# Four of seven norms computed in two halves, latent tokens ahead of context tokens

**Profile.** The page is one execution under the profiler, slowest core; times in us unless marked ns, Lnnn a source line. Parts: engine busy times, 40 slices in busy tenths (PEclk is TensorE's granted clock), DMA queues, the critical chain, the costliest instruction groups (busy, mean ns, idle before and its releaser), DMA issues.

```text
span 2302.2 us, 29466 instructions
## 1 busy us (share of the span) xinstructions
PE 2208.1 (96%) x11848; PEld 1874.8 (81%) x11848; DVE 1308.3 (57%) x2164; ACT 844.6 (37%) x1420; POOL 68.4 (3%) x75
## 2 busy tenths in 40 slices
PE   6999999998999999999999999999999989998998
PEld 3887788777888887788888878877878878998998
DVE  5768774655562334556766455565547554555554
ACT  4322223444463223432222342222235454445443
POOL 0000001000000000100000100000010000000000
PEclk9999999999999999999999999999999997998999
DMA  7545544320112222333444324455432221544453
GB/s 276 205 151 188 201 151 138 114 74 30 58 63 79 98 97 75 110 128 137 176 158 158 121 92 137 140 202 192 143 121 108 67 65 55 202 153 164 169 197 123
DMA packets 72983, 306.11 MB, mean 133 GB/s; under 512 B 7440, under 2 KB 13328, under 8 KB 56848
## 3 DMA queue, kind: packets, MB, share of 16 engines
q1 hardware_dynamic: 53984, 236.95, 30.1%
q10 hardware_dynamic: 18864, 67.29, 8.2%
HBM read 298.97 MB, written 5.24 MB: 132 GB/s over the span
## 4 chain that ended last, share of the span: by engine, by line
PE 70%; DVE 3%; ACT 1%; issue 1%; DMA 1%; DVEq 0%; ACTq 0%
PE ps L514 21%; PE ps L515 20%; PE ps L516 20%; PE ps L885 1%; PE ps L759 1%; PE ps L576 1%; PE ps L550 0%; PE ps L925 0%; PE ps L737 0%; PE ps L934 0%; PE ps L874 0%; PE ps L936 0%; PE ps L767 0%; PE ps L739 0%; PE ps L740 0%
## 5 line engine op out<-in xcount | busy, mean ns | idle before, releaser
L1026 ACT CAST w_hi<-w_raw 128x1024 fp32r<-128x1024 f32 (+5 forms) x516 | 446.1, 872 | 1106.1 <-PE ps L516 805.8
L1500 DVE TENSOR_TENSOR w_lo<-w_raw,w_hi 128x1024 fp32r<-128x1024 f32 (+5 forms) x516 | 513.4, 1002 | 575.9 <-ACT w_hi L1026 574.1
L514 PE MATMUL ps<-xn_hi,w_hi 128*128 128x512 f32 (+1 forms) x2208 | 804.2, 364 | 31.4 <-DVE xn_lo L1583 13.4
L515 PE MATMUL ps<-xn_hi,w_lo 128*128 128x512 f32 (+1 forms) x2208 | 792.9, 359 | 0.0
L516 PE MATMUL ps<-xn_lo,w_hi 128*128 128x512 f32 (+1 forms) x2208 | 792.7, 359 | 0.0
L514 PEld LDWEIGHTS ps<-xn_hi,w_hi 128*128 128x128 f32 x2208 | 422.8, 191 | 105.8 <-issue 41.8
L516 PEld LDWEIGHTS ps<-xn_lo,w_hi 128*128 128x128 f32 x2208 | 422.4, 191 | 61.2
L515 PEld LDWEIGHTS ps<-xn_hi,w_lo 128*128 128x128 f32 x2208 | 423.1, 192 | 58.7
L514 PE MATMUL ps<-split_scratch,w_hi 128*128 128x512 f32 (+1 forms) x976 | 354.2, 363 | 0.6 <-DVE split_scratch L1911 0.6
L515 PE MATMUL ps<-split_scratch,w_lo 128*128 128x512 f32 (+1 forms) x976 | 350.8, 359 | 0.0
L516 PE MATMUL ps<-split_scratch,w_hi 128*128 128x512 f32 (+1 forms) x976 | 350.4, 359 | 0.0
(11 more groups left out here) (164 smaller groups left out, 1549.4 us busy)
## 6 DMA issues: line engine op xcount, KB each, us to landing
w_raw<-in_up SPq DMA_DIRECT2D x88, 1024.0 KB, 4.8
ada_w<-in_ada ACTq DMA_DIRECT2D x128, 512.0 KB, 4.6
w_raw<-in_merge SPq DMA_DIRECT2D x48, 768.0 KB, 4.3
w_raw<-in_dn SPq DMA_DIRECT2D x32, 768.0 KB, 4.8
w_raw<-in_dn SPq DMA_DIRECT2D x32, 640.0 KB, 4.3
w_raw<-in_proj SPq DMA_DIRECT2D x20, 1024.0 KB, 4.8
w_raw<-in_wout SPq DMA_DIRECT2D x16, 512.0 KB, 4.1
w_raw<-in_uk SPq DMA_DIRECT2D x16, 384.0 KB, 3.5
```

Of the source, the lines that this page charges most:

```text
L514: nc.tensor.matmul(out, w_hi, hi, start=first, stop=False)
L515: nc.tensor.matmul(out, w_lo, hi, start=False, stop=False)
L1026: nc.scalar.copy(wh[:, u % 2, h, 0:w], raw[:, u % RAW, h, 0:w]).then_inc(hi_ready, 1)
L1500: nc.vector.tensor_tensor(wl[:, u % 2, h, 0:w], raw[:, u % RAW, h, 0:w], wh[:, u % 2, h, 0:w].bitcast(F32), ALU.subtract).then_inc(split_r ...
```

**Old kernel.**

| what | value |
|---|---|
| runs | 2302.78 us median of 3 (2296.47 to 2304.04) |
| profiled execution | 2303.96 us, of which the span of instructions is 2302.2 |
| mean granted clock of TensorE | 0.975 of full speed |
| PE busy | 2208.1 us, 96% of the span, 11848 matmuls |
| DVE, ACT, POOL busy | 1308.3 us (57%), 844.6 us (37%), 68.4 us (3%) |
| memory | 306.11 MB moved, mean 133 GB/s |

**Computes.**

```python
for l in range(DEPTH):                       # DEPTH = 2
    x   = x   + 0.5 * mx[2] * swiglu(modulate(rms_norm(x,   norm_g[l, 0]), mx[0], mx[1]), w_in_a, w_out_a)
    ctx = ctx + 0.5 * mc[2] * swiglu(modulate(rms_norm(ctx, norm_g[l, 0]), mc[0], mc[1]), w_in_a, w_out_a)
    px = modulate(rms_norm(x,   norm_g[l, 1]), mx[3], mx[4]) @ w_in[l]
    pc = modulate(rms_norm(ctx, norm_g[l, 1]), mc[3], mc[4]) @ w_in[l]
    # differential attention, latent attention, Fourier mixing on px, pc
    x = x + mx[5] * merge_branches(...)      # ends with @ w_out[l]
    x = x + 0.5 * mx[8] * swiglu(modulate(rms_norm(x, norm_g[l, 2]), mx[6], mx[7]), w_in_b, w_out_b)
    if l == 0: ...                           # the same two steps for ctx
return rms_norm(x, final_norm_g)
```

**Modification.** A table `SPLIT` names four norms, (0, 1), (0, 2), (1, 0) and (1, 1); (0, 0), (1, 2) and the last one stay. For these four:

- PE (`last_units`): the last two units ahead of the norm, 6 and 7, are computed for latent columns first, then for context columns, each matmul with 256 columns, into two PSUM banks. The statistics of the latent tokens (`half_stat`) stand behind the context columns of unit 6, the broadcast of their 1/rms between the two halves of the context columns of unit 7.
- PE (`split_pair`): the pair behind the norm takes its latent columns for all chunks, then its context columns. The statistics and the broadcast of the context tokens stand behind the second and the fourth latent chunk.
- ACT and DVE (`split_norm_and_pair`): gates, squares, root, reciprocal and the normalised chunks are done in halves of 256 columns. The rounding and the splits of the pair's own weights (units u and u + 1) move from the turns of units 6 and 7 into the norm, the last of them between the first latent chunks.
- POOL (`sum_squares`): the last addition is made in two.

Its core:

```diff
+SPLIT = [(0, 1), (0, 2), (1, 0), (1, 1)]
...
+        def norm_after(m):
+
+            for n, (l, k) in enumerate(SPLIT):
+                if m is (M["wout", l] if k == 2 else M["down", l - 1 + k, 1 - k, 1]):
+                    return n
+            return None
...
+            def half_stat(cols):
+
+                for n, squares in enumerate((acc, sq[:, (DC - 1) % 2])):
+                    for k, t in enumerate((cols.start, cols.start + P)):
+                        ins = nc.tensor.matmul(ps[:, B_ST, 0:4], squares[:, t:t + P], mean_x[:, 6 - 2 * k:10 - 2 * k],
+                                               start=n == 0 and k == 0, stop=n == 1 and k == 1)
+                ins.then_inc(stat_done, 1)
+
+            def last_units(m, n, unit_half):
+
+                for cols in (LAT, CTX):
+                    for j in (DC - 2, DC - 1):
+                        u, q = m["u"] + j, m["q"] + j
+                        if cols is LAT:
+                            pair_free(q)
+                        for h in range(2):
+                            half(u, h)
+                            ins = unit_half(u, h, ps[:, 2 * (q % 2) + (cols is CTX), cols], cols)
+                            if cols is CTX:
+                                ins.then_inc(half_used, 1)
+                                if (j, h) == (DC - 2, 1):
+                                    pe.wait_ge(lat_acc, n + 1)
+                                    pe.wait_ge(lat_sq, 2 * n + 2)
+                                    half_stat(LAT)
+                                elif (j, h) == (DC - 1, 0):
+                                    norm_row(LAT)
+                        if cols is LAT:
+                            ins.then_inc(lat_used, 1)
+
+            def split_pair(l, k, d):
+
+                m = M[("pre", l, k)]
+                u, q, c0 = m["u"], m["q"], done["chunk"]
+                both = (l < DEPTH - 1 or k == 0, True)
+                order = [(0, c, j, h) for p in range(DC // 2) for j in range(2) for c in (2 * p, 2 * p + 1) for h in range(2)]
+                outs = [(j, h) for j in range(2) if both[j] for h in range(2)]
+                order += [(1, c, j, h) for c in range(DC // 2) for j, h in outs]
+                order += [(1, c, j, h) for j, h in outs for c in range(DC // 2, DC)]
+                for n, (context, c, j, h) in enumerate(order):
+                    if n == DC:
+                        pe.wait_ge(acc_ready, FREE + d + DC - 1)
+                        pe.wait_ge(sq_ready, d + DC)
+                        half_stat(CTX)
+                    if n == 2 * DC:
+                        norm_row(CTX)
+                    if not context and c == 0:
+                        if h == 0:
+                            pair_free(q + j)
+                        half(u + j, h)
+                    pe.wait_ge(ylo_ready, FREE_NX + c0 + DC * context + c + 1)
+                    cols = CTX if context else LAT
+                    ins = product(ps[:, 2 * ((q + j) % 2) + h, cols], wtile(u + j, h, c), xnh[:, c, cols],
+                                  xnl[:, c, cols], c == 0, c == DC - 1)
+                    if c == DC - 1 and context == both[j]:
+                        ins.then_inc(half_used, 1)
...
+                    n = norm_after(m)
+                    for j in range(DC if n is None else DC - 2):
...
+                    if n is not None:
+                        last_units(m, n, unit_half)
...
+                            if norm_after(m) is not None and i * 4 + j >= DC - 2:
+                                continue
...
+                def latent_square(j):
+                    act.wait_ge(lat_gated, 2 * n + j - DC + 3)
+                    act.wait_ge(acc_ready, FREE + d + j - 1)
...
+                def context_square(j):
+                    act.wait_ge(psum_free, FREE + before["q"] + j + 1)
+                    nc.scalar.activation(sq[:, j % 2, CTX], x[:, j, CTX], ACT.Square).then_inc(sq_ready, 1)
...
+                latent_square(DC - 2)
+                latent_square(DC - 1)
+                round_half(u, 0)
+                context_square(DC - 2)
+                std(SEQ // P)
+                round_half(u, 1)
+                act.wait_ge(lat_used, 2 * n + 2)
+                scaled(LAT, S_X, 0)
+                round_half(u + 1, 0)
+                scaled(LAT, S_X, 1)
+                round_half(u + 1, 1)
+                context_square(DC - 1)
+                scaled(LAT, S_X, 2)
+                scaled(LAT, S_X, 3)
+                std(CTX_LEN // P)
+                for c in range(4, DC):
+                    scaled(LAT, S_X, c)
+                act.wait_ge(half_used, 2 * u)
+                for c in range(DC):
+                    scaled(CTX, S_C, c)
...
+                    if norm is not None and j == DC - 2:
+                        pool.wait_ge(lat_sq, 2 * norm + 1)
+                        pool.wait_ge(acc_ready, FREE + d + j)
+                        nc.gpsimd.tensor_tensor(acc[:, LAT], acc[:, LAT], sq[:, j % 2, LAT], ALU.add).then_inc(lat_acc, 1)
+                        cols = CTX
...
+                def latent_gate(j):
+                    dve.wait_ge(lat_used, 2 * n + j - DC + 3)
+                    gated(j, LAT, S_X).then_inc(lat_gated, 1)
...
+                def context_gate(j):
+                    used(before["u"] + j, 1)
+                    gated(j, CTX, S_C).then_inc(psum_free, 1)
...
+                latent_gate(DC - 2)
+                latent_gate(DC - 1)
+                split_half(u, 0)
+                context_gate(DC - 2)
+                rstd(SEQ // P)
+                split_half(u, 1)
+                for cols, s_ in ((LAT, S_X), (CTX, S_C)):
+                    dve.wait_ge(rb_ready, done["group"] + 1)
+                    by_rstd(cols, 0)
+                    scaled(cols, s_, 0, 0)
+                    by_rstd(cols, 1)
+                    for c in range(DC):
+                        if (cols, c) == (LAT, 0):
+                            split_half(u + 1, 0)
+                        low(cols, c)
+                        if (cols, c) == (LAT, 0):
+                            context_gate(DC - 1)
+                        if (cols, c) == (LAT, 1):
+                            split_half(u + 1, 1)
+                        if (cols, c) == (LAT, 3):
+                            rstd(CTX_LEN // P)
+                        if c + 1 < DC:
+                            scaled(cols, s_, c + 1, 0)
+                        if c + 2 < DC:
+                            by_rstd(cols, c + 2)
+                    done["group"] += 1
+                    dve.drain().then_inc(rb_used, 1)
```

More of the change, by code:

```diff
@@ L595, in x_norm, with norm_row @@
                 part(sq[:, (DC - 1) % 2], False).then_inc(stat_done, 1)
+                norm_row(cols)
+                done["chunk"] += DC
+            def norm_row(cols):
                 done["norm"] += 1
@@ L598, in x_norm @@
                 row((B_RB, B_RB2)[done["group"] % 2], 0, cols)
-                done["chunk"] += DC
+            def half_stat(cols):
[4 more added lines that the diff above has]
+                ins.then_inc(stat_done, 1)
@@ new lines, in split_pair @@
+            def split_pair(l, k, d):
[23 more added lines that the diff above has]
+                        ins.then_inc(half_used, 1)
+                done["chunk"] += 2 * DC
@@ L608, in norm_and_pair @@
                                                                ("down", l, 0, 1) if k == 1 else ("wout", l)]
+                if (l, k) in SPLIT:
+                    split_pair(l, k, before["d"])
+                    return
                 x_norm(before["d"], width(l < DEPTH - 1 or k < 2))
@@ L685, in ffn, with unit_half @@
                     pe.wait_ge(h_ready, FREE + m["f"] - 1)
-                    for j in range(DC):
+                    def unit_half(u, h, out, cols):
+                        for kk in range(nf // 2):
+                            c = h * (nf // 2) + kk
+                            if c == nf - 1:
+                                pe.wait_ge(h_ready, FREE + m["f"])
+                            ins = product(out, wtile(u, h, kk), hh[:, c, cols], hl[:, c, cols], c == 0, c == nf - 1)
+                        return ins
+                    n = norm_after(m)
+                    for j in range(DC if n is None else DC - 2):
                         u = m["u"] + j
@@ L994, in _ @@
                 done["chunk"] += DC
-                for j in range(2, DC):
+                n = norm_after(m)
+                for j in range(2, DC if n is None else DC - 2):
                     u = m["u"] + j
@@ L1443, in sum_squares, with x_norm @@
                                             ).then_inc(acc_ready, 1)
-            def x_norm():
-                done["norm"] += 1
-                done["chunk"] += DC
+            def x_norm(l, k):
+                done["norm"] += 1 + ((l, k) in SPLIT)
+                done["chunk"] += DC * (1 + ((l, k) in SPLIT))
             nc.gpsimd.memset(eps[:], RMS_EPS)
```

(27 more changed lines are left out.)

52 lines of the change are left out of this document (35 added, 17 removed).

**Forecast.** PE was taken as the bound: what it executes, its waits and its clock. Terms -26.9 + 7.3 + 14.2 = -5.4, with 6.0 us of low clock, made +0.6: 2303.4 us on the median, no change forecast; range 2294 to 2310.5.

**Outcome.** About level: a run takes 0.24% less time than it did.

| | before | changed |
|---|---|---|
| median of 20 runs each | 2303.65 us (2296.47 to 2306.34) | **2299.11 us** (2290.06 to 2305.07) |
| ratio | | 0.9976, 95% interval 0.9967 to 0.9985 |
| profiled execution, span | 2303.96, 2302.2 us | 2296.27, 2294.5 us |
| mean granted clock in it | 0.975 | 0.983 |
| PE busy, matmuls | 2208.1 us, 11848 | 2205.3 us, 12412 |

The change makes the kernel 4.5 us faster by the medians, 3.5 to 7.6 by the interval. I had forecast 2303.4, which was 0.6 us more than the median known then (2302.78): the time is missed by 4.3 us, the change by 5.1. A gain of 4.5 us lies inside the 6.9 us that I had called impossible to tell from none; with 20 runs of each kernel it can be told.

What follows compares the result with a forecast made beforehand.

Steps and rivals of the forecast that it cites:

- PE's own work in there, at 2.4 GHz, is 0.95 + 1.06 + 1.59 = 3.60 us: At each norm, from first statistics to the pair's first product: statistics in two parts and broadcast take PE 3.60 us.
- I cost the division at nothing: Statistics and broadcast in two portions cost nothing extra; bounds -0.1 and, for two restarts of PE, +0.2 us a norm.
- Waiting that goes: PE's waiting in the gaps at the four norms disappears: 33.17 less 14.40 us, 18.8 us.
- The clock before: Behind the four norms PE spends 17.4 us at half speed, which loses 8.1 us.
- Halves: Around the norms, 564 products split into two of 256 columns cost 0.0129 us more each, 7.3 us.
- The rival that they cost almost nothing: Splitting 564 products into 256-column halves costs nearly nothing, some 6 us below the forecast: 2297.4; chance 0.03.
- The new wait: PE waits ahead of the first latent product 2.3 us, 3.5 before layer 0's MLP; 0.7 more at chunk 1.
- The second wait: Ahead of latent chunk 1, which comes 1.4 us after chunk 0, PE waits 0.7 us with a restart.
- The wait behind (1, 1): Behind pair (1, 1), ACT's table load and the next unit's first weights cause 1.0 us of new waiting.
- Weights and x from memory: Loads of the weights behind the pair and the 2 MB copy of x start later but stay hidden.
- The clock in the new kernel: One short fall of 3.4 us to the low clock at each of the four norms costs 6.0 us.
- The rival that it stays down for 10 us: Clock falls and stays down 10 us behind three or four norms: +7.8 or +12.2 us, 2310.6 or 2315.0; chance 0.13.

Runs made afterwards that it cites:

- e3: Kernel before with the down projections' first part, three times, issued as 256 latent then 256 context columns instead of 512: 2311.72 us, 1.0037 of before.
- e2: Kernel before with 4, 3 and 14 unread products of 512 columns filling the three gaps of each of the four norms: 2289.71 us, 0.9943 of before.
- e4: Changed kernel with the first two high and low parts ahead of the second unit's weight rounding and splitting, its first half taken for both chunks first: 2289.08 us.
- e5: Changed kernel with low parts first, plus ACT rounding the unit behind pair (1, 1) early, after context chunks 4 and 5: 2284.25 us, 0.9918 of before.
- e1: Changed kernel with 20 products of 256 columns (28 before layer 0's second MLP) filling the wait ahead of each pair: 2296.73 us, 0.9968 of before.
- e7: Changed kernel with 14 ready products of 256 columns added ahead of unit 6 before norm (0, 1): 2299.46 us, 0.9986 of before.
- e8: Kernel before with 7 ready products of 512 columns added ahead of unit 6 before norm (0, 1): 2302.39 us, 1.0002 of before.
- e6: Changed kernel with the statistics and the broadcast of each half issued twice at all four norms: 2302.10 us, 0.9992 of before.
- e9: e5 with weight roundings and splits moved still earlier in the strict queues and unit 7's context gate behind both splits: 2286.02 us, 0.9937 of before.

**Why the prediction was wrong.**

The ledger of the forecast against the traces, for the four norms together, by the distances of PE's starts (us):

| term | forecast | measured |
|---|---|---|
| before: from the statistics to the pair | 33.2 | 33.2 |
| before: low clock behind it | 8.1 | 9.0 |
| changed: statistics and broadcasts | 14.4 | **9.5** |
| changed: halves | 7.3 | 7.3 |
| changed: waits | 14.2 | 15.0 |
| changed: low clock | 6.0 | 6.0 |
| changed: restarts of PE's stream | 0 | 1.7 |
| sum | +0.6 | -2.7 |

9.5 is, with the starts of each norm, 2.33 + 2.46 + 2.38 + 2.34; 15.0 is 2.73 + 3.65 + 2.73 + 2.73 ahead of the pairs, 0.50 + 0.47 + 0.50 + 0.19 ahead of chunk 1, and 1.52 behind pair (1, 1). The halves are the number of split products by e3's price. The restarts are first products that take longer: 16 behind statistics and broadcasts, 0.08 each, are 1.3 of the 1.7. The sum agrees with the -2.6 of the stretches.

- **The step that failed** is the first one, "PE's own work in there, at 2.4 GHz, is 0.95 + 1.06 + 1.59 = 3.60 us", with what stood on it, the 14.40 that I subtracted from the waiting and "I cost the division at nothing". I summed durations. In a stream of matmuls a row's duration runs past the start of the next, which I had used rightly for the products, and not for these. Behind a gap the end of the work was really waited for; among ready products it is covered. e2 shows 2.56 for the same whole-width instructions, the changed kernel 2.38 in halves: 4.9 us too much in the new kernel, of which 4.2 is the reading of durations and 0.7 that two portions take a little less than the whole. With the 1.3 us of restarts behind them, which the division brings and for which I had put nothing (my upper bound was 0.2 us a norm, and 0.33 came), they cost 10.8 where I had 14.4. The Trainium skill ("Perfetto Trace Analysis", section "Tensor Engine Instruction (MATMUL, LD_WEIGHTS)") says that TensorE's end times are estimated by the profiler and not observed; the 0.95 against 0.81 to the next start fits that, though matmuls that really overlap would show the same.
- **Waiting that goes** (18.8): too small for the same reason, 33.2 less the 10.2 of e2's four norms is 22.9.
- **The clock before** (8.1): 9.0 is all that the four pairs took beyond their products at 2.4 GHz, of which 8.4 is slow products: near.
- **Halves** (7.3): right, by e3's products. The rival that they cost almost nothing fell.
- **The new wait** (2.3 and 3.5, then 0.7): 2.57 and 3.50, put down to DVE's low part, with ACT's rounding between the first two high parts. e4 shows that the weight operations make it. The chain was forecast closely: the pair starts 7.65 us behind the latent statistics at (0, 1), and I had 7.75. But PE's own work in that time is 4.92 us and not 5.35, by the same reading of durations (0.95 and 0.80 for what takes 0.81 and 0.36 to the next start, with 0.08 behind each), and so the wait is longer. What the latent statistics cost less than I thought thus comes back as waiting; the gain on the forecast is that of the context half, which has no such wait behind it: 4 x (1.80 - 1.17) = 2.5 us, less 0.7 of restarts. The second wait is 0.50 by the starts where I counted 0.7, and 0.19 at (1, 1), where the clock had fallen by then. The wait behind (1, 1) is 1.36 where 1.0 was forecast; e5 shows that it is ACT's table load and rounding.
- **Weights and x from memory**, costed at nothing: no wait for a load shows behind the pairs.
- **The clock in the new kernel**: one short fall at each norm, as taken, 6.0 us by the slow products; without the falls e1 is 5.0 us shorter. The rival that it stays down for 10 us fell at all four.
- **What the sum left out**: 1.8 us more, 4.5 by the medians less the 2.7. By the clocks of the runs, 2 x (1 - clock) x span, the mean time at the low clock is 112.7 us in 50 runs of before and 84.3 us in the 20 of the changed kernel. The norms account for 24 of the 28 between them (the falls at the norms last 37.5 us together in the one profile and 13.6 in the other); the other 4 or 5, at 0.44 each, are about 2 us, an estimate that would cover the missing 1.8. That the attention stages are at the low clock less often in the changed kernel is what the clocks of the runs say; why, e7 and e8 didn't settle, and it stays open.

My range (2294.0 to 2310.5) held the result; what it was built for, a clock that stays down, was not where the error lay.

**What to carry to other kernels.**

When work is moved from a gap into a stream of ready work, price it by the distance to the next start, not by its duration: the part that was waited for at the end of a chain is covered there. Ask too whether a wait follows it: ahead of a wait that a chain on other engines sets, cheaper work only makes the wait longer. Where a wait remains, look at what the strict queues hold that the next product doesn't need (here two roundings and two splits), and put it behind the first small piece; the same waiting in pieces may also leave the clock up. And compare stretches between landmarks before believing a total: here two profiles of unchanged code differ by 5 us in one stage, more than the whole effect.

**What the runs showed of the hardware.**

- A wait of 2.57 us (3.50 at (0, 2)) came with a fall of 3.4 us at each norm of the changed kernel, with or without a second wait of 0.34 behind it; 0.58, 0.81 and 0.15 spread over 4 us (e4) came with none, and nor did 2.73 us filled with products on data that nobody reads (e1). The length of the wait alone doesn't decide it: in e6 the clock fell behind the wait of 2.04 us at (0, 1) and (1, 1) and not at (1, 0), and in e9 behind one of 1.69 us at (1, 1) and not at the three others, and in the kernel before 2.76 us brought no fall. In the kernel before, filling some 5 us of such gaps a norm with 21 products (e2) was worth more than the change itself.
- A fall cost 1.0 to 1.45 us (e1), not the full 3.4 x 0.44 = 1.5, as with the clock up the second wait and short delays came back.
- Among ready products, four small fp32 matmuls of statistics took 0.81 us to the next start and two of a broadcast 0.36, and the first product behind each 0.08 more than the others.
- Over the 20 runs of the changed kernel time follows the mean clock: 2290.06 us at 0.986, 2299.03 at 0.981, 2305.07 at 0.978, 15 us for 37 us more at the low clock, 0.40 us each, near the 0.44 of the earlier trace rows.
